# One tile's returned rows move from VectorE to ScalarE and GpSimd in the tail of a two-block layer, and three placements move ahead of the last second projection

## The chip, the cores and the metric

The kernel runs on one core of a Trainium2 chip. The metric is device time in microseconds (us) for one execution. The core has TensorE (PE in the profile; PEld is its weight load), VectorE (DVE), ScalarE (ACT), GpSimd (POOL) and SyncE (SP, which here only issues DMAs). Each engine runs its own list of instructions in order; the lists meet only through semaphores, which an engine waits for by count and which an instruction or a finished DMA raises.

## The reference, cut to what matters

Two blocks work on 512 tokens of width 1024. The change lies at the end of the second, in the mixture of experts whose result is added to the residual `x` (here called `xres`). Each token picks two of 32 experts, of hidden width 256.

```python
def hier_moe(h, ...):
    ...
    within = jnp.sum(jax.nn.one_hot(top_i, 8) * top_p[..., None], axis=1)
    combine = jax.nn.one_hot(g_idx, 4)[:, :, None] * (g_w * within)[:, None, :]   # two weights per token
    out = jnp.zeros_like(hf)
    for g in range(N_EXPERT_GROUPS):
        a = jnp.einsum('nd,edf->nef', hf, w_gate[g])
        u = jnp.einsum('nd,edf->nef', hf, w_up[g])
        act = jax.nn.silu(a) * u * combine[:, g, :, None]
        out = out + jnp.einsum('nef,efd->nd', act, w_down[g])
    return out
...
x = x + hier_moe(rmsnorm(x, ffn_norm[l]), ...)
```

## The kernel before, in words

Everything is held with tokens on the 128 partitions: `xres` has four tiles (t = 0 to 3) of 128 tokens x 1024. Up to the experts, the kernel computes dense projections, with each weight split by GpSimd into a high and a low part (`w_hi`, `w_lo`: a cast, then a subtraction). This part matters here only as a place where GpSimd and VectorE work at the same time.

**The expert steps.** The kernel calculates only the picks that were made. Experts are handled two at a time in 24 steps: 16 pairs with up to 64 rows each, and 8 overflow pairs for what did not fit. Of each step, PE computes the first projection (`project`, line 1200), ScalarE and VectorE the gate (`sa`, `act`), PE turns the result (line 1255), ScalarE copies it (`actT`, line 1811), and PE computes the second projection (`down`, line 1215). ScalarE then copies the rows to `yg`, and GpSimd scatters them by an indirect DMA into `y_scratch`, a table in memory with one row for each token's first pick (k = 0) and one for its second (k = 1).

**The tail.** The last two steps, 22 and 23 (`LAST`), don't go through `y_scratch`. ScalarE (`high`, line 1798) writes the high part of their scaled rows, and VectorE (`low`, line 2563) the low part, for each step j = 0, 1 in two halves of 512 columns, c = 0, 1. PE then puts the rows at their tokens by multiplying with one-hot matrices (`place(j, c, t)`, line 1222, two matmuls, high and low), and sums both steps in a PSUM bank for each half c and tile t: 16 placements, 32 matmuls. VectorE adds each bank to `xres` (`add_placed`, line 2575).

The rows of the other 22 steps come back meanwhile. SP issues eight loads of 512 KB (line 598), for t = 0 to 3 and in each tile for k = 0, 1, into `back`; both loads of a tile raise `back_in[t]` by 16 each, and whoever uses the tile waits for 32, so for both. `add_back(t)` (line 2569) is two VectorE instructions of 128 x 1024: `xres = back * share + xres`, where `share` is the pick's weight of each token. All its tensor inputs lie in SBUF. `low` and `add_placed` have one tensor input in PSUM and one in SBUF.

**What sets the order.** All lists are written out by hand. VectorE's in the tail is low(0,0), add_back(0) for k = 0, low(0,1), add_back(0) for k = 1, add_back(1), low(1,0), low(1,1), add_back(2), three add_placed, add_back(3), five add_placed. `placing` counts: 1 when the one-hot matrices are made, then one for each `low`. The last second projection, `down(23)`, waits for `placing` 3 (low(0,1) has read the same PSUM banks). PE then does six placements of step 22, waits for `placing` 4 (low(1,0)), and goes on. SP issues the output in eight pieces of 256 KB (line 602), each when `add_placed` of that half and tile is done, in the order c = 0, t = 0 to 3, then c = 1.

Two semaphores earlier in the kernel, `btok_done` and `bT_done`, tell SP when two buffers of the second block's scan are free; PE raises `bT_done` first.

Of the kernel before, what the change touches and what calls it, by code (L numbers as in the profile page):

```python
# [9 lines left out]
ALU = mybir.AluOpType  # L10
ACT = mybir.ActivationFunctionType
# [5 lines left out]
TT = S // P  # L17
# [171 lines left out]
def program(nc, d, out):  # L189
# [12 lines left out]
    with ExitStack() as ctx:  # L202
# [3 lines left out]
        def sem(name):  # L206
            return ctx.enter_context(nc.semaphore(name))
# [11 lines left out]
        share = sb("share", [P, 2, TT])  # L219
# [16 lines left out]
        p_part = ps[1][:, 3, P:P + 4 * PAIRS].rearrange("p (g q) -> p g q", g=4)  # L236
        p_views = [(ps[1 - i], ps[i][:, 0:2, :], ps[i][:, 2, :], ps[i][:, 3, :]) for i in range(2)]
        HOME = {0: 0, 8: 1}
        OUT_ORDER = [(c, t) for c in range(2) for t in range(TT)]

        def p_out(c, t):
# [17 lines left out]
        xres = at("xres", 0, [P, TT, D])  # L259
# [140 lines left out]
        gate_saved = [sem(f"gate_saved{i}") for i in range(2)]  # L400
        z_saved = sem("z_saved")
        acs_copied = sem("acs_copied")
        btok_done, bT_done = sem("btok_done"), sem("bT_done")
        mT_half, sz_ready, gated = sem("mT_half"), sem("sz_ready"), sem("gated")
        recip_ready, x_act, x_dve, y_act, y_dve = (sem(n) for n in ("recip_ready", "x_act", "x_dve", "y_act", "y_dve"))
        rt_step, rt_act = sem("rt_step"), sem("rt_act")
# [7 lines left out]
        turned, xT_ready, gu_done, sa_ready, act_ready = (sem(n) for n in ("turned", "xT_ready", "gu_done", "sa_ready", "act_ready"))  # L414
        act_turned, actT_ready, dn_done, y_ready = (sem(n) for n in ("act_turned", "actT_ready", "dn_done", "y_ready"))
        back_in = [sem(f"back_in{t}") for t in range(TT)]
        out_ready = sem("out_ready")
        share_saved, slots_set, placing, out_full = sem("share_saved"), sem("slots_set"), sem("placing"), sem("out_full")
        out_done = sem("out_done")
        mT_ready = sem("mT_ready")  # L420
# [46 lines left out]
        def _(sp):  # L467
# [57 lines left out]
                halves(w2, 0, Z2 + 256 * i, 256)  # L525
            halves(w2, 0, Z2 + 1536)

            sp.wait_ge(btok_done, 1)
            sp.wait_ge(z_saved, 16)
            sp.dma_start(sz[0][:], gates_dram[2]).then_inc(sz_back[0], 16)  # L530
            sp.wait_ge(bT_done, 1)
            sp.wait_ge(z_saved, 48)
            sp.dma_start(sz[1][:], gates_dram[3]).then_inc(sz_back[1], 16)
            halves(d["w_ssd_branch_2"][0], 0, 0)
# [71 lines left out]
        def _(pe):  # L606
# [456 lines left out]
            for c in range(TT):  # L1063
                tok = slice(P * c, P * (c + 1))
                for half in range(2):
                    spread(c, half)
                tokens(n=256, banks=ALL)
                pe.wait_ge(m_ready, 4 * (c + 1))
                pe.wait_ge(xd_ready, c + 1)
                s = turns.take()  # L1070
                for h in range(32):
                    for l in (slice(0, HD), slice(HD, P)):
                        last = pe.matmul(ps[s][l, h // 8, HD * (h % 8):HD * (h % 8 + 1)], decay[:, h, l], xd[:, h, :],  # L1073
                                         start=True, stop=True)
                last.then_inc(turn_full, 1)
                if c > 0:
                    pe.wait_ge(st_ready, c)
                    s = turns.take()
                    for g in range(4):
                        last = pe.matmul(ps[s][:, g, :], cT[:, g, tok], state[:, 512 * g:512 * (g + 1)], start=True, stop=True)  # L1080
                    last.then_inc(turn_full, 1)
                if c < TT - 1:
                    products(c + 1)
                    if c == TT - 2:
                        pe.drain().then_inc(bT_done, 1)
                    pe.wait_ge(xe_ready, c + 1)
                    s = turns.take(ALL)
                    for g in range(4):
                        turns.bank(g, turns.k)
                        last = pe.matmul(ps[s][:, g, :], btok[:, c, P * g:P * (g + 1)], xe[:, 8 * g:8 * (g + 1), :],  # L1090
                                         start=True, stop=True)
                    last.then_inc(turn_full, 1)
                    if c == TT - 2:
                        pe.drain().then_inc(btok_done, 1)

            tokens()

# [105 lines left out]
            def down(s):  # L1203
                if s == HALF_STEP:
                    return down_half()
                pe.wait_ge(actT_ready, s + 1)
                pe.wait_ge((spill_dn_in if spills(s) else dn_in)[s % 3], 16 * loads(s))
                if s == LAST[1]:
                    pe.wait_ge(placing, 3)
                elif s > 0:  # L1210
                    pe.wait_ge(y_ready, s)
                for c in range(2):
                    for f in range(2):
                        for h, b in zip(halves, buffers(s)):
                            last = pe.matmul(p_dn[h, c, :], actT[:, f, h], w_dn[b][:, f, 512 * c:512 * (c + 1)], start=(f == 0), stop=(f == 1))  # L1215
                    if s in LAST and c == 0:
                        last.then_inc(dn_done, 1)
                last.then_inc(dn_done, 1)
# [16 lines left out]
            for s in range(STEPS):  # L1235
                pe.wait_ge(xT_ready, s + 1)
                if s > 0:
                    pe.wait_ge(act_ready, s)
                project(s)
                if s == 0:  # L1240
                    turn_slot(1)
                    pe.wait_ge(rt_step, 5)
                    for i in range(2 * TT):
                        last = pe.matmul(p_over, hot_r[:, i, :], over_c[:, i, :], start=(i == 0), stop=(i == 2 * TT - 1))
                    last.then_inc(over_made, 1)
                if s > 0:
                    down(s - 1)
                    if spills(s + 2):
                        turn_slot(s + 2)
                pe.wait_ge(act_ready, s + 1)  # L1250
                if s == HALF_STEP:
                    last = pe.transpose(p_act[:, 0:P], act[:, 0:P], ident[:])
                else:
                    for f in range(2):
                        last = pe.transpose(p_act[:, P * f:P * (f + 1)], act[:, f:HID:2], ident[:])
                last.then_inc(act_turned, 1)
            down(STEPS - 1)
            pe.wait_ge(placing, 3)
            for c, t in OUT_ORDER[0:6]:
                place(0, c, t)  # L1260
            pe.wait_ge(placing, 4)
            for c, t in OUT_ORDER[0:4]:
                place(1, c, t)
# [8 lines left out]
        def _(pool):  # L1272
# [98 lines left out]
            for s in range(LAST[0] + 1):  # L1371
                if s + 3 < STEPS:
                    pool.wait_ge(turned, s + 1)
                    gather(s + 3)
                if spills(s + 3):
                    pool.wait_ge(gu_done, s + 1)
                    overflow_gate_up(s + 3)
                if s > 0:
                    scatter(s - 1)
                    if spills(s + 2):  # L1380
                        pool.wait_ge(dn_done, s)
                        overflow_down(s + 2)
                if s == 1:
                    pool.wait_ge(zero_set, 1)
                    for q in (pair_of(t) for t in LAST):
                        nc.gpsimd.indirect_dma_start(y_dram, bass.IndirectOffsetOnAxis(ap=out_u[:, q:q + 1], axis=0), zero[:], None,
                                                     bounds_check=2 * S - 1, oob_is_err=False).then_inc(slots_set, 16)
                if s == 10:
                    pool.wait_ge(share_saved, 16)
                    for j in range(2):  # L1390
                        nc.gpsimd.indirect_dma_start(slot_share[:, j:j + 1], None, share_dram,
                                                     bass.IndirectOffsetOnAxis(ap=share_u[:, j:j + 1], axis=0),
                                                     bounds_check=2 * S - 1, oob_is_err=False).then_inc(slots_set, 16)

        @block.scalar
        def _(act_eng):
# [403 lines left out]
            for s in range(STEPS):  # L1800
                A.wait_ge(gu_done, s + 1)
                if s > 0:
                    A.wait_ge(act_ready, s)
                n = HID // 2 if s == HALF_STEP else HID
                A.activation(sa[:, 0:n], ps[0][:, 0, 0:n], ACT.Silu).then_inc(sa_ready, 1)  # L1805
                if s - 1 in LAST:
                    high(s - 1)
                elif s > 0:
                    evacuate(s - 1)
                A.wait_ge(act_turned, s + 1)  # L1810
                A.activation(actT[:].rearrange("p f n -> p (f n)")[:, 0:n], ps[0][:, 1, 0:n], ACT.Copy).then_inc(actT_ready, 1)
            high(STEPS - 1)

        @block.vector
        def _(V):
# [761 lines left out]
            V.wait_ge(slots_set, 64)  # L2577
            V.wait_ge(dn_done, LAST[0])
            low(0, 0)
            add_back(0, (0,))  # L2580
            low(0, 1)
            add_back(0, (1,))
            add_back(1)
            for c in range(2):
                low(1, c)
            add_back(2)
            for c, t in ((0, 0), (0, 1), (0, 2)):
                add_placed(c, t)
            add_back(3)
            for c, t in ((0, 3), (1, 0), (1, 1), (1, 2), (1, 3)):  # L2590
                add_placed(c, t)


# [13 lines left out]
```

## Time and profile before

| | |
|---|---|
| median of 3 runs | 1325.99 us (1325.37 to 1327.44) |
| the profiled execution: its own time | 1328.76 us |
| its span, first to last instruction | 1327.0 us |
| PE busy | 1273.4 us (96%) |
| VectorE busy | 636.8 us (48%) |
| GpSimd busy | 736.1 us (55%) |
| ScalarE busy | 379.5 us (29%) |
| mean granted TensorE clock | 0.991 |

Times within the profile are counted from the start of its span. A row of the timeline gives start, duration, engine, line, operation, tiles and count; in brackets stands how long the engine was idle before and what ended that. Runs of like instructions are merged in one row with their count. Shares over the whole span say little about the last 25 us, where the change lies: the views are read for that stretch.

### The profile page before, as it was taken

Reading aid. Unit: us, or ns where it says so; the run is one execution under the profiler, and the core shown is the slowest. Engines: PE = TensorE matmul, PEld = TensorE weight load, DVE = VectorE, ACT = ScalarE, POOL = GpSimd, SP = SyncE. Lnnn points to the kernel's source line nnn. Section 1 sums busy time; section 2 is a strip of 40 time slices with the busy share of each in tenths; the row PEclk is TensorE's granted clock in tenths of the full one; section 3 lists DMA queues with packets and bytes.
Section 4 is the critical chain, followed back from the end, with each engine's and each line's share of the span. In section 5 each row is a group of like instructions: output and inputs, shape, how many; then the busy total and the mean of one; then the engine's idle time right before and its main releaser. Section 6 shows DMA issues by size and latency. Waiting matters only on the chain.

```text
span 1327.0 us, 19014 instructions
## 1 busy us (share of the span) xinstructions
PE 1273.4 (96%) x7444; PEld 919.6 (69%) x7444; DVE 636.8 (48%) x1030; ACT 379.5 (29%) x755; POOL 736.1 (55%) x758
## 2 busy tenths in 40 slices
PE   7899989999999999999999999899998899999997
PEld 7688868787788776888887887688877433333333
DVE  3134262438894484624855678643315432222225
ACT  5111263412332584112123643341003011111111
POOL 6566745567576401766774445866761365555530
PEclk9899999999999999999999999999999899999999
DMA  6613210442233200243222214452278299999965
GB/s 242 178 48 127 73 55 8 127 164 71 88 101 123 96 1 1 95 135 120 96 64 75 70 49 144 178 219 96 95 312 339 107 376 409 408 404 408 403 227 190
DMA packets 86558, 216.40 MB, mean 163 GB/s; under 512 B 24261, under 2 KB 33197, under 8 KB 72901
## 3 DMA queue, kind: packets, MB, share of 16 engines
q1 hardware_dynamic: 62844, 199.23, 40.7%
q0 software_dynamic: 14064, 8.45, 2.1%
q10 hardware_dynamic: 9560, 7.51, 1.8%
q8 instruction: 59, 0.97, 0.3%
q14 instruction: 31, 0.25, 0.1%
HBM read 252.85 MB, written 25.96 MB: 210 GB/s over the span
## 4 chain that ended last, share of the span: by engine, by line
PE 76%; DMA 6%; DVE 6%; POOL 3%; ACT 3%; DVEq 2%; issue 1%; ACTq 1%; POOLq 1%; SPq 0%
PE ps L184 17%; PE ps L186 17%; PE ps L185 17%; PE ps L1200 9%; PE ps L1215 4%; DMA w_gu<-w_up 3%; DMA xg<-rows_scratch,row_u 2%; POOL w_lo L1279 2%; PE ps L868 1%; ACTq L1472 1%; POOL w_hi L1276 1%; PE ps L989 1%; DVE pr L2129 1%; PE ps L1073 1%; ACT pr L1442 1%
## 5 line engine op out<-in xcount | busy, mean ns | idle before, releaser
L1276 POOL CAST w_hi<-stage 128x512 fp32r<-128x512 f32 (+1 forms) x292 | 190.8, 695 | 370.2 <-PE ps L186 361.6
L1279 POOL TENSOR_TENSOR w_lo<-stage,w_hi 128x512 fp32r<-128x512 f32 (+1 forms) x292 | 388.0, 1360 | 10.9 <-issue 0.7
L184 PE MATMUL ps<-hi,w_hi 128*128 128x512 f32 (+1 forms) x608 | 236.9, 390 | 0.5 <-ACTq L1641 0.5
L185 PE MATMUL ps<-hi,w_lo 128*128 128x512 f32 (+1 forms) x608 | 235.0, 387 | 0.0
L186 PE MATMUL ps<-lo,w_hi 128*128 128x512 f32 (+1 forms) x608 | 235.0, 387 | 0.0
L184 PE MATMUL ps<-w_hi,hi 128*128 128x512 f32 (+1 forms) x488 | 176.9, 363 | 4.9 <-POOL w_lo L1279 4.3
L185 PE MATMUL ps<-w_hi,lo 128*128 128x512 f32 (+1 forms) x488 | 175.4, 360 | 0.0
L186 PE MATMUL ps<-w_lo,hi 128*128 128x512 f32 (+1 forms) x488 | 175.2, 359 | 0.0
L1200 PE MATMUL ps<-w_gu,xT 128*64 128x512 f32 x736 | 165.4, 602 | 0.5 <-DMA w_gu<-w_up 0.4
L184 PEld LDWEIGHTS ps<-hi,w_hi 128*128 128x128 f32 x608 | 114.2, 188 | 27.0 <-issue 3.0
L186 PEld LDWEIGHTS ps<-lo,w_hi 128*128 128x128 f32 x608 | 114.2, 188 | 23.3
L185 PEld LDWEIGHTS ps<-hi,w_lo 128*128 128x128 f32 x608 | 114.2, 188 | 22.5
L1200 PEld LDWEIGHTS ps<-w_gu,xT 128*64 128x64 f32 x736 | 53.1, 138 | 95.7 <-issue 93.1
L184 PEld LDWEIGHTS ps<-w_hi,hi 128*128 128x128 f32 x488 | 92.7, 190 | 21.5 <-issue 4.0
L186 PEld LDWEIGHTS ps<-w_lo,hi 128*128 128x128 f32 x488 | 92.6, 190 | 13.7
L185 PEld LDWEIGHTS ps<-w_hi,lo 128*128 128x128 f32 x488 | 92.7, 190 | 13.3
L2478 DVE TENSOR_TENSOR xT<-ps,ffn_kp 128x1024 f32<-128x1024 f32 x24 | 29.4, 1224 | 141.0 <-PE ps L1200 125.7
L1215 PE MATMUL ps<-w_dn,actT 128*64 128x512 f32 x368 | 83.0, 592 | 1.7 <-DVE yl L2563 1.7
L1327 POOL DMA_INDIRECT xg<-rows_scratch,part_u x56 | 56.2, 1004 | 17.0 <-issue 17.0
L1215 PEld LDWEIGHTS ps<-w_dn,actT 128*64 128x64 f32 x368 | 27.5, 137 | 52.4 <-issue 52.2
L1805 ACT ACTIVATE sa<-ps 128x256 f32<-128x256 f32 (+1 forms) x24 | 9.1, 379 | 170.0 <-PE ps L1200 167.1
L1358 POOL DMA_INDIRECT y_scratch<-yg,out_u x22 | 22.2, 1011 | 63.0 <-ACT yg L1790 60.3
(483 smaller groups left out, 1756.7 us busy)
## 6 DMA issues: line engine op xcount, KB each, us to landing
stage<-w_in SPq DMA_DIRECT2D x84, 512.0 KB, 4.5
w_gu<-w_gate SPq DMA_DIRECT2D x32, 1024.0 KB, 13.4
w_gu<-w_up SPq DMA_DIRECT2D x32, 1024.0 KB, 15.5
w_dn<-w_down SPq DMA_DIRECT2D x32, 1024.0 KB, 12.4
stage<-w_out SPq DMA_DIRECT2D x16, 512.0 KB, 4.6
stage<-w_ssd_branch SPq DMA_DIRECT2D x16, 512.0 KB, 4.7
stage<-w_in SPq DMA_DIRECT2D x20, 256.0 KB, 3.0
stage<-w_attn_branch SPq DMA_DIRECT2D x8, 512.0 KB, 4.2
```

Of the source, the lines that this page charges most:

```text
L184: pe.matmul(out, x[0], w[0], start=first, stop=False)
L185: pe.matmul(out, x[1], w[0], start=False, stop=False)
L186: return pe.matmul(out, x[0], w[1], start=False, stop=last)
L868: last = pe.transpose(p_t[:, h % 2, P * kb:P * (kb + 1)], pr(b)[:, h, P * kb:P * (kb + 1)], ident[:])
L989: last = pe.matmul(s[h][:, 0:P * (n + 1)], qT2[lanes, 2 * g + h // 2, P * n:P * (n + 1)], kT2[g // 2][lanes, g % 2, 0:P * (n + 1)], start= ...
L1200: last = pe.matmul(p_gu[h], xT[:, k, h], w_gu[b][:, :, k, :], start=(k == 0), stop=(k == KC - 1))
L1215: last = pe.matmul(p_dn[h, c, :], actT[:, f, h], w_dn[b][:, f, 512 * c:512 * (c + 1)], start=(f == 0), stop=(f == 1))
L1276: nc.gpsimd.tensor_copy(hi[:, b, k, 0:n], stage[:, b, k, 0:n])
L1279: last = nc.gpsimd.tensor_tensor(lo[:, b, k, 0:n], stage[:, b, k, 0:n], hi[:, b, k, 0:n].bitcast(F32), ALU.subtract)
L1327: nc.gpsimd.indirect_dma_start(xg[s % 3][:, HID * g:HID * (g + 1)], None, quarters, bass.IndirectOffsetOnAxis(ap=part_u[:, g, q:q + 1], ax ...
L1358: nc.gpsimd.indirect_dma_start(y_dram, bass.IndirectOffsetOnAxis(ap=out_u[0:p, q:q + 1], axis=0), yg[s % 3][0:p], None, bounds_check=2 * S ...
L2478: V.tensor_tensor(xT[:], ps[0][:, 2:4, :].rearrange("p c (k t) -> p (c k) t", t=P), bc(ffn_kp[:], 2, P), ALU.mult)\
```

## The change

For tile 0, the two products `back * share` are made by ScalarE, in place and after its copy of the last `actT`. GpSimd then adds the two products, drains, and adds the sum to `xres`. VectorE leaves tile 0 out, so that its list is low(0,0), add_back(1) for k = 0, low(0,1), add_back(1) for k = 1, add_back(2), low(1,0), low(1,1), add_back(3), a wait for GpSimd, and the eight add_placed. PE does three placements of step 22 (c = 0, tiles 2, 3, 0) as soon as `placing` is 2, ahead of `down(23)`; the other three of the six stay behind it. The two scan semaphores are merged into one, which SP waits to see at 2.

```diff
+        PLACED_FIRST = ((0, 2), (0, 3), (0, 0))
...
-        btok_done, bT_done = sem("btok_done"), sem("bT_done")
+        bc_done = sem("bc_done")
...
-            sp.wait_ge(btok_done, 1)
+            sp.wait_ge(bc_done, 2)
             sp.wait_ge(z_saved, 16)
             sp.dma_start(sz[0][:], gates_dram[2]).then_inc(sz_back[0], 16)
-            sp.wait_ge(bT_done, 1)
...
+            pe.wait_ge(placing, 2)
+            for c, t in PLACED_FIRST:
+                place(0, c, t)
             down(STEPS - 1)
             pe.wait_ge(placing, 3)
             for c, t in OUT_ORDER[0:6]:
-                place(0, c, t)
+                if (c, t) not in PLACED_FIRST:
+                    place(0, c, t)
...
+            pool.wait_ge(first_scaled, 1)
+            nc.gpsimd.tensor_tensor(back[:, 0, :], back[:, 0, :], back[:, TT, :], ALU.add)
+            pool.drain()
+            nc.gpsimd.tensor_tensor(xres[:, 0, :], xres[:, 0, :], back[:, 0, :], ALU.add).then_inc(first_added, 1)
...
+            A.wait_ge(back_in[0], 32)
+            for k in range(2):
+                last = A.activation(back[:, TT * k, :], back[:, TT * k, :], ACT.Copy, scale=share[:, k, 0:1])
+            last.then_inc(first_scaled, 1)
             high(STEPS - 1)
...
             low(0, 0)
-            add_back(0, (0,))
+            add_back(1, (0,))
             low(0, 1)
-            add_back(0, (1,))
-            add_back(1)
+            add_back(1, (1,))
+            add_back(2)
             for c in range(2):
                 low(1, c)
-            add_back(2)
-            for c, t in ((0, 0), (0, 1), (0, 2)):
-                add_placed(c, t)
             add_back(3)
-            for c, t in ((0, 3), (1, 0), (1, 1), (1, 2), (1, 3)):
+            V.wait_ge(first_added, 1)
+            for c, t in OUT_ORDER:
                 add_placed(c, t)
```

## Rows read from the trace of the kernel before

**Rows 1.** Chain of waits, 1200 to 1327 us: start, duration, what
```profile
1303.11 1.74 PE ps L1215 x8
...
1305.78 0.75 DVE yl L2563
```
**Rows 2.** Timeline of VectorE in the tail
```profile
1306.45 1.27 DVE L2569 SCALAR_TENSOR_TENSOR xres<-back,share,xres 128x1024 f32<-128x1024 f32 x1
1307.80 0.75 DVE L2563 SCALAR_TENSOR_TENSOR yl<-ps,slot_share,yh 128x512 fp32r<-128x512 f32 x1
1308.46 3.99 DVE L2569 SCALAR_TENSOR_TENSOR xres<-back,share,xres 128x1024 f32<-128x1024 f32 x3
1312.53 1.41 DVE L2563 SCALAR_TENSOR_TENSOR yl<-ps,slot_share,yh 128x512 fp32r<-128x512 f32 x2
...
1318.37 2.63 DVE L2569 SCALAR_TENSOR_TENSOR xres<-back,share,xres 128x1024 f32<-128x1024 f32 x2
1321.08 3.08 DVE L2575 TENSOR_TENSOR xres<-xres,ps 128x512 f32<-128x512 f32 x5
```
**Rows 3.** Loads of `back`, by issue: count, issue ns, start; us from issue to landing
```profile
L598 SPq DMA_DIRECT2D back<-y_scratch x2: 326/384/443, 1299.8 to 1300.2; - x2
DMA to landing us min/median/max: 3.6/4.1/4.5
...
L598 SPq DMA_DIRECT2D back<-y_scratch x2: 432/432/432, 1300.7 to 1301.1; - x2
DMA to landing us min/median/max: 6.1/6.8/7.6
...
L598 SPq DMA_DIRECT2D back<-y_scratch x1: 448/448/448, 1302.4 to 1302.4; - x1
DMA to landing us min/median/max: 8.8/8.8/8.8
```
**Rows 4.** ScalarE: timeline of the tail, and one line, ns min/median/max
```profile
1307.17 0.37 ACT L1811 ACTIVATE actT<-ps 128x256 f32<-128x256 f32 x1
1310.75 0.69 ACT L1798 ACTIVATE yh<-ps,slot_share 128x512 fp32r<-128x512 f32 x1 [3.20 <-PE ps L1215]
...
L1776 ACT ACTIVATE xn<-xres,st x4: 1134/1134/1149, 1006.8 to 1009.9; 128x1024 f32<-128x1024 f32 x4
```
**Rows 5.** Lines of GpSimd and VectorE, ns min/median/max, first and last start
```profile
L1305 POOL TENSOR_TENSOR lo<-yT,hi x4: 1258/1258/1278, 177.7 to 181.4; 128x512 fp32r<-128x512 f32 x4
...
L2282 DVE TENSOR_TENSOR xtok<-xtok,sz x4: 2295/2424/3378, 841.1 to 870.3; 128x2048 f32<-128x2048 f32 x4
L1279 POOL TENSOR_TENSOR w_lo<-stage,w_hi x1: 3148/3148/3148, 841.6 to 841.6; 128x512 fp32r<-128x512 f32 x1
...
L2163 DVE SCALAR_TENSOR_TENSOR bT<-cpad,cols,bT x7: 941/1098/1778, 548.9 to 556.3; 128x512 f32<-128x512 f32 x7
```
**Rows 6.** Timelines of VectorE and GpSimd around 935 us
```profile
935.44 2.29 DVE L2307 SCALAR_TENSOR_TENSOR both<-sgb,ps 128x2048 f32<-128x2048 f32 x1 [15.53 <-PE ps L186]
...
935.54 2.29 POOL L1276 CAST w_hi<-stage 128x512 fp32r<-128x512 f32 x4 [3.42 <-PE ps L186]
```
**Rows 7.** Timeline of PE in the tail
```profile
1308.69 3.65 PE L1215 MATMUL ps<-w_dn,actT 128*64 128x512 f32 x16 [1.72 <-DVE yl L2563]
1312.28 0.50 PE L1222 MATMUL ps<-yh,place_r 128*128 128x512 f32 x1
...
1319.44 0.39 PE L1222 MATMUL ps<-yl,place_r 128*128 128x512 f32 x1
```
**Rows 8.** Output pieces, by issue: as rows 3
```profile
L602 SPq DMA_DIRECT2D out<-xres x1: 332/332/332, 1321.8 to 1321.8; - x1
DMA to landing us min/median/max: 2.0/2.0/2.0
...
L602 SPq DMA_DIRECT2D out<-xres x1: 332/332/332, 1324.2 to 1324.2; - x1
DMA to landing us min/median/max: 2.4/2.4/2.4
```

More of the change, by code:

```diff
@@ L416, in program @@
         back_in = [sem(f"back_in{t}") for t in range(TT)]
-        out_ready = sem("out_ready")
+        out_ready, first_scaled, first_added = sem("out_ready"), sem("first_scaled"), sem("first_added")
         share_saved, slots_set, placing, out_full = sem("share_saved"), sem("slots_set"), sem("placing"), sem("out_full")
@@ L1084, in _ @@
                     if c == TT - 2:
-                        pe.drain().then_inc(bT_done, 1)
+                        pe.drain().then_inc(bc_done, 1)
                     pe.wait_ge(xe_ready, c + 1)
@@ L1093, in _ @@
                     if c == TT - 2:
-                        pe.drain().then_inc(btok_done, 1)
+                        pe.drain().then_inc(bc_done, 1)
             tokens()
```

## The prediction

> **What bounds the kernel now.** I read the page's engine shares first. PE is busy nearly throughout, so a change elsewhere can only pay where PE is not what ends last. Next comes the chain of waits over the last steps. It runs on PE up to the first half of the second projection of step 22, at 1304.9, and on VectorE from 1305.78 to the last add_placed [rows 1]. So the tail is VectorE's, and VectorE's timeline tells what a microsecond there is worth [rows 2]: from 1306.45 to 1324.16 its instructions follow each other with gaps under 0.1 us. Every instruction taken from that list shortens the kernel, and every wait put into it lengthens it, one for one. Two more views show what the list leans on: the landings of the `back` loads [rows 3], and what ScalarE, GpSimd and PE do meanwhile.
>
> **The change part by part.**
>
> *Two add_backs leave VectorE.* Each takes 1.28, and the pair from 1318.37 holds the list up to 1321.08 [rows 2]. Gain 2.71.
>
> *add_back(1) stands where add_back(0) stood.* This is a new wait. Add_back(0) for k = 0 started at 1306.45 [rows 2]. Its tile had landed at 1299.8 + 3.6 = 1303.4 and 1300.2 + 4.5 = 1304.7. The loads of tile 1 were issued at 1300.7 and 1301.1 and landed at 1306.8 and 1308.7 [rows 3], and the wait is for both. Before, add_back(1) began only as the second of the three from 1308.46, so at 1309.8, and the landing was hidden. Now VectorE stands still until 1308.72 plus the time that a signal takes, 0.14 from the end of low(0,1) at 1308.55 to PE's start at 1308.69 [rows 2, 7]: 1308.86, a loss of 2.41. Behind this wait is low(0,1), for which `down(23)` waits on PE. So PE, ScalarE's next two copies and everything after shift as well. Bounds: 0, if tile 1 lands by 1306.45; a landing 1 us later costs 3.4. I take 2.41. Tile 2 landed at 1302.4 + 8.8 = 1311.2 [rows 3], before its turn in either list. Tile 3 was used without a gap at 1318.37 [rows 2], and its new turn, worked out below, is later than that.
>
> *Two products on ScalarE.* Its `actT` ends at 1307.54, and it sat idle for 3.20 until 1310.75 [rows 4]. Tile 0 has long landed. A copy with a scale of this shape takes 1.14 [rows 4], two end at 1309.82, and GpSimd sees it at 1309.96. Queued behind are the last two copies for step 23, which the later `down(23)` moves from 1310.75 to about 1313.2. Cost 0; without that cover, at most 2.3.
>
> *Two additions on GpSimd.* By themselves they are off the path. GpSimd's two-input instruction of 128x512 takes 1.258 [rows 5], so 128x1024 takes at most 2.52, two take 5.0, and `first_added` would come at 1315. VectorE's wait for it comes after 1319 in any of the cases below, so it costs nothing there. The question is what they do to VectorE. The trace does not show GpSimd beside add_back, but it shows the pair of kinds elsewhere. VectorE's product of two SBUF tensors takes 2.295 and reached 3.378 where GpSimd's subtraction ran, and that subtraction took 3.148 in place of 1.258 [rows 5]. An instruction of add_back's kind with half its elements, both tensors in SBUF, took up to 1.778 beside GpSimd [rows 5], though a whole add_back takes 1.28. The engines took turns. With one input in PSUM the two pass each other: 2.29 beside four GpSimd casts that took 2.29 together [rows 6]. So low and add_placed are free of it, and the add_backs are not. One GpSimd instruction of 1.258 held VectorE for 3.378 - 2.295 = 1.08 [rows 5], so twice as many elements hold it for 2.2 (at most 2.52).
>
> Step by step: add_back(1) for k = 0 runs from 1308.86 to 1310.13. GpSimd, ready at 1309.96, takes its turn then and holds until about 1312.3. Low(0,1) passes it, and 0.75 of the hold is covered. Add_back(1) for k = 1 would start at 1310.9 and is held 1.3, to about 1313.5. GpSimd's second addition waited for it and goes next. Add_back(2) for k = 0 comes 0.1 later and is held for about 2.0. Sum 3.3. Bounds: 0, if the two did not meet, and 2 x 2.52 = 5.0 with no cover. I take 3.3, since the nearest rows are the same kinds of instruction on the same engines.
>
> The Trainium skill, SBUF — State Buffer, section "Who interferes with whom", has a rule against this change: a VectorE instruction with two SBUF inputs and a GpSimd instruction that reads SBUF share a port, one has it for its whole instruction, and the other stands still. The rows agree on who meets whom. On the size they show a hold of 1.08 of 1.258, so a little less than the whole. By the whole instruction the sum would be 0.6 longer.
>
> *Three placements ahead of down(23).* PE's 32 placement matmuls start 0.23 apart (1312.28 to 1319.44 in 31 steps) [rows 7]. Six need 1.4, and PE was idle for 1.72 before `down(23)` [rows 7], a gap that the later low(0,1) widens to about 4. Their wait, `placing` 2, is met at 1306.5, when PE still turns `act`. Cost 0; with no gap, 1.4 on PE. It brings nothing either: the banks are then due before VectorE comes to add them. PE's last two tiles follow low(1,1) by 4 us, and VectorE adds them 6 us after it.
>
> *Eight add_placed in one go.* Their number and time stay. But their outputs now leave back to back. In the run of five before, a piece's time to landing grew from 2.0 to 2.4 [rows 8], 0.1 a piece; eight in a row end at 2.7. Cost 0.3 (0 to 0.4).
>
> *The merged scan semaphore.* PE raises the second count where it raised `btok_done`, for which SP's first load waited already; the load behind it had its condition earlier. 0.
>
> **Sum.** -2.7 + 2.4 + 3.3 + 0.3 = +3.3 us. The last add_placed then ends near 1327.2 in place of 1324.16. The profiled execution would have a span of 1330.3 and its own time 1328.76 + 3.3 = 1332.1. The runs' median lies 2.8 below the profiled time, so the forecast is 1325.99 + 3.3 = 1329.3.
>
> **The rivals.**
>
> *A: the landing costs, GpSimd does not.* -2.7 + 2.4 + 0.3 = 0, so 1326.0. For it: no row has these two instructions side by side, and the second addition could slip in during a landing wait or a low. Against it: rows 5. Chance 0.15.
>
> *B: neither costs.* Tile 1 is there in time and the engines pass each other, as was meant: -2.7 + 0.3 = -2.4 and 1323.6, not slower. It needs a landing 2.3 earlier than in this trace and the opposite of rows 5. A GpSimd addition that meets only low and add_placed would do for the second. Chance 0.07.
>
> *C: tile 1 lands early, and the additions still hold.* VectorE starts add_back(1) at 1306.45 as before, and GpSimd then stands in front of both add_back(2), for about 2.4 and 1.9: -2.7 + 4.3 + 0.3 = +1.9, 1327.9. It decides between landings of 1306.45 and 1308.7. Chance 0.08.
>
> *D: GpSimd goes first.* If tile 1 lands after GpSimd is ready at 1309.96 (1.2 later than here), the first addition runs ahead of add_back(1) and so of low(0,1), with no low to cover it. The wait is then 3.6 or more, and the hold moves to add_back(1) for k = 0: 3.6 + 4.1 - 2.7 + 0.3 = +5.3, 1331.3. Chance 0.08.
>
> **How the numbers follow.** The forecast has 0.62. Its own range is from +2.0 to +4.6 (hold 2 x 1.08 to 2 x 2.52 in part, landing 0.6 to either side): 1328.0 to 1330.6. A measurement of this kernel tells 0.2% from no change, 2.65 us. Of the forecast's 0.62, 0.17 stays below that. Slower: 0.45 + 0.08 (D) = 0.53. Within: 0.17 + 0.15 (A) + 0.08 (C) = 0.40. Faster: 0.07 (B, in part). For 8 in 10 the range goes from A's time, a little under it, to just short of D's: 1325.8 to 1331.0.
>
> **What would show each step.** In the changed profile, the first add_back should start near 1308.9 after an idle stretch of some 2.3 us ended by a DMA. Low(0,1) should end near 1310.9 and `down(23)` start near 1311.1. Two of the six add_backs should last some 2.5 to 3.3 in place of 1.28, or start late by as much, while GpSimd's two additions run from about 1310 to 1315.7. The wait for `first_added` should show no idle time. The last add_placed should end near 1327.2, and its output take 2.7. The prediction is wrong if all six add_backs last 1.28 (A), if the first starts at 1306.5 (C, with B), or if GpSimd's first addition starts before the first add_back (D).

## The result, and the profile after

The changed kernel is slower. Its median is 1330.25 us (7 runs, 1329.41 to 1333.48) against 1325.99 for the kernel before (7 runs), a ratio of 1.0035 (95% interval 1.0024 to 1.0045). The forecast was 1329.3, with a range of 1325.8 to 1331.0. Timed a second time, beside other runs, it had 1328.37 against 1325.89: 1.0022 (1.0010 to 1.0034). The two intervals overlap, and +2.5 to +4.3 us is what the measurement can say.

The trace tells where it went. First VectorE's timeline in the tail of the changed kernel, the counterpart of [rows 2]: start, duration, line, operation, count; in brackets the idle time before and what ended it. Lines 2576, 2582 and 2588 are low, add_back and add_placed.

```profile
1304.64 0.75 DVE L2576 SCALAR_TENSOR_TENSOR yl<-ps,slot_share,yh 128x512 fp32r<-128x512 f32 x1 [1.79 <-ACT yh L1807]
1306.23 1.28 DVE L2582 SCALAR_TENSOR_TENSOR xres<-back,share,xres 128x1024 f32<-128x1024 f32 x1 [0.84 <-DMA back<-y_scratch]
1307.59 0.75 DVE L2576 SCALAR_TENSOR_TENSOR yl<-ps,slot_share,yh 128x512 fp32r<-128x512 f32 x1
1308.25 5.93 DVE L2582 SCALAR_TENSOR_TENSOR xres<-back,share,xres 128x1024 f32<-128x1024 f32 x3
1314.26 1.41 DVE L2576 SCALAR_TENSOR_TENSOR yl<-ps,slot_share,yh 128x512 fp32r<-128x512 f32 x2
1315.59 2.63 DVE L2582 SCALAR_TENSOR_TENSOR xres<-back,share,xres 128x1024 f32<-128x1024 f32 x2
1320.49 4.87 DVE L2588 TENSOR_TENSOR xres<-xres,ps 128x512 f32<-128x512 f32 x8 [2.27 <-POOL xres L1402]
```

Three things are new. There is an idle stretch of 0.84 that a DMA ended, so the first add_back starts 1.59 after low(0,0) where it started 0.67 after it [rows 2]. The next three add_backs take 5.93, where three in a row took 3.99 [rows 2]. And VectorE waits 2.27 for GpSimd's second addition. Against that stand the two add_backs that are gone.

The stretch from the start of low(0,0) to the end of the last add_placed was 18.38 before (1305.78 to 1324.16) [rows 1, 2]. It is 20.72 now (1304.64 to 1325.36). The sum: 18.38 - 2.71 + 0.92 + 1.94 + 2.2 = 20.7. Its terms are the two add_backs that are gone, the later first add_back (1.59 for 0.67), the longer three (5.93 for 3.99), and the wait of 2.27 less the usual gap of 0.07 to 0.14.

GpSimd in the same stretch, and its drain, the instruction that makes the second addition wait for the first (line 1401; ns min/median/max, first and last start):

```profile
1308.57 3.17 POOL L1400 TENSOR_TENSOR back<-back 128x1024 f32<-128x1024 f32 x1 [11.18 <-ACT back L1823]
1317.13 3.32 POOL L1402 TENSOR_TENSOR xres<-xres,back 128x1024 f32<-128x1024 f32 x1 [5.39 <-issue]
...
L1401 POOLq DRAIN  x1: 8515/8515/8515, 1308.5 to 1308.5; - x1
```

The first addition ends at 1311.74. The drain behind it, begun at 1308.5, lasts 8.5 and so ends at 1317.0; the second addition starts only then. "Issue" means that the profile shows nothing for which it waited. The second addition then runs into the last add_back, which ends at 1318.22.

At the outputs, the last of the eight pieces takes 2.6 to land, 0.2 more than before [rows 8]:

```profile
L602 SPq DMA_DIRECT2D out<-xres x1: 333/333/333, 1325.4 to 1325.4; - x1
...
DMA to landing us min/median/max: 2.6/2.6/2.6
```

So this one trace explains +2.5 between low(0,0) and the end. When low(0,0) starts differs by several us from execution to execution (1300.0 to 1305.8 in the traces of this study). What was changed ahead of it is small: a semaphore, and in one run each a drain on GpSimd and the order of the loads. Hence the table below compares the stretch.

### The profile page after: what moved, and what is told of

It reads as the page before. It is cut to its first block, busy times and chain, and to the rows that moved or that the text cites. A ratio compares the mean times of both kernels' runs of the same rounds, so it can differ in the third digit from the quotient of the medians.

```text
span 1328.4 us, 19015 instructions
## 1 busy us (share of the span) xinstructions
PE 1274.3 (96%) x7444; PEld 919.3 (69%) x7444; DVE 637.3 (48%) x1028; ACT 382.0 (29%) x757; POOL 743.6 (56%) x760
## 4 chain that ended last, share of the span: by engine, by line
PE 75%; DMA 6%; DVE 5%; POOL 4%; issue 3%; ACT 3%; DVEq 1%; POOLq 1%; ACTq 1%; SPq 0%
PE ps L184 17%; PE ps L186 17%; PE ps L185 17%; PE ps L1200 9%; PE ps L1215 4%; DMA xg<-rows_scratch,row_u 3%; POOL w_lo L1283 2%; DMA w_gu<-w_up 2%; PE ps L868 1%; POOL w_hi L1280 1%; ACTq L1481 1%; PE ps L989 1%; DVE pr L2142 1%; PE ps L1073 1%; PE ps L1191 1%
```

## The experiments

The theory was that three things eat the 2.71: the landing of tile 1, GpSimd's additions beside add_back, and GpSimd's second addition coming late because of the drain. The main rivals were that the additions are harmless and the landing is all, and that PE's placements or its clock have a part. All runs, with the stretch from low(0,0) to the last add_placed; each ratio is to the kernel before as timed beside that run (medians 1325.27 to 1326.05), and each stretch is read from one trace:

| run | stretch us | median us | ratio to before (95%) |
|---|---|---|---|
| before | 18.38 | 1325.99 | |
| changed, first time | 20.72 | 1330.25 | 1.0035 (1.0024 to 1.0045) |
| changed, again | 21.09 | 1328.37 | 1.0022 (1.0010 to 1.0034) |
| semaphore for the drain | 21.10 | 1328.29 | 1.0020 (1.0009 to 1.0031) |
| early drain | 20.53 | 1329.40 | 1.0029 (1.0017 to 1.0042) |
| no additions | 16.83 | 1325.08 | 0.9994 (0.9983 to 1.0006) |
| placements only | 18.38 | 1326.47 | 1.0002 (0.9990 to 1.0014) |
| additions late | 20.39 | 1327.65 | 1.0011 (0.9997 to 1.0025) |
| tile 1 loaded first | 19.74 | 1328.27 | 1.0019 (1.0004 to 1.0034) |
| PE kept busy | 21.09 | 1327.99 | 1.0023 (1.0009 to 1.0037) |
| one product | 17.11 | 1323.25 | 0.9979 (0.9965 to 0.9994) |
| PE adds | 16.84 | 1323.67 | 0.9981 (0.9968 to 0.9994) |

**A semaphore in place of the drain.**

```diff
-            nc.gpsimd.tensor_tensor(back[:, 0, :], back[:, 0, :], back[:, TT, :], ALU.add)
-            pool.drain()
+            nc.gpsimd.tensor_tensor(back[:, 0, :], back[:, 0, :], back[:, TT, :], ALU.add).then_inc(first_scaled, 1)
+            pool.wait_ge(first_scaled, 2)
```

> The changed kernel, with the drain between GpSimd's two additions replaced by a semaphore that the first addition raises and the second waits for. In the changed kernel the drain ended 5.3 us after the first addition, the second then started 5.4 us late, and VectorE waited 2.3 for it. If the drain itself is what takes the 5.3 us (theory 1: it settles something left by the indirect DMAs; theory 2: it cannot finish while VectorE's two-input instructions have the port), the second addition starts within 0.3 us of the first one's end, plus at most one add_back of 1.28 in front of it, the wait for first_added goes, and a second add_back is held instead, for 1.9 to 2.2 us: about 0 to -0.5 us against the changed kernel, so 1329.5 to 1330.3. If the second addition itself is late to be dispatched (theory 3), the gap of 5.4 stays, and so does the time. The rival on the whole sum, that GpSimd and VectorE do not meet, expects all add_backs at 1.28 and 1328.

VectorE's three add_backs, and both additions:

```profile
1306.68 7.65 DVE L2582 SCALAR_TENSOR_TENSOR xres<-back,share,xres 128x1024 f32<-128x1024 f32 x3
...
1306.21 2.34 POOL L1400 TENSOR_TENSOR back<-back 128x1024 f32<-128x1024 f32 x1 [11.17 <-ACT back L1823]
1308.64 3.25 POOL L1402 TENSOR_TENSOR xres<-xres,back 128x1024 f32<-128x1024 f32 x1
```

The gap is gone: the first addition ends at 1308.55, the second starts at 1308.64. Now both fall beside add_backs, which take 7.65 in place of 3.99, 3.66 more. The wait for `first_added` is gone too. The stretch is 0.4 longer than the changed kernel's first one: what the drain's delay no longer costs, the second hold and a longer landing (1.62 of idle time) do. So the drain's delay is gone as expected, but not the 0 to 0.5 that it was to give back, and the median, 1328.29, lies below the 1329.5 to 1330.3 expected. Theory 3, a late dispatch, falls.

**An early drain.**

```diff
+            pool.drain()
             pool.wait_ge(first_scaled, 1)
```

> The changed kernel, with one more drain on GpSimd, right after its last indirect DMA and ahead of its wait for ScalarE, where it has 9 us of idle time. If the drain's length is a debt of the indirect DMAs that is paid once (theory 1), the early drain takes it, the second drain ends 0.1 to 0.3 us after the first addition, and VectorE's wait for first_added goes: the profile looks as in the run with the semaphore, 1329.5 to 1330.3. If it is the port (theory 2) or the dispatch (theory 3), the drain between the additions is as long as before, some 5 us past the first addition, and the time is that of the changed kernel, 1330.3.

The two drains (lines 1399 and 1402), and the additions:

```profile
L1399 POOLq DRAIN  x1: 6528/6528/6528, 1295.5 to 1295.5; - x1
...
L1402 POOLq DRAIN  x1: 3271/3271/3271, 1307.9 to 1307.9; - x1
...
1307.91 3.17 POOL L1401 TENSOR_TENSOR back<-back 128x1024 f32<-128x1024 f32 x1 [11.17 <-ACT back L1824]
1311.22 3.16 POOL L1403 TENSOR_TENSOR xres<-xres,back 128x1024 f32<-128x1024 f32 x1
```

The early drain runs to 1302.0, 5.3 past the last scatter, which ended at 1296.73. The second ends at 1311.2, 0.1 after the first addition. So the 5.3 is a debt left by what GpSimd did before, paid by the next drain and only once, and VectorE, idle for most of the early drain, does not cause it. Theory 2 falls. Theory 1 stands in so far as the debt is paid once; that the indirect DMAs leave it is argued from the place, since no run left them out. Both additions fall beside add_backs again, which take 7.87 for 3.99.

**No additions.** GpSimd's two additions are left out and the drain stays; tile 0 lacks its returned rows.

> The changed kernel without GpSimd's two additions, so that tile 0 lacks its returned rows; ScalarE's two products and all waits stay. If the additions cost by holding the port and by the late first_added, all six add_backs take 1.28 and the wait for first_added is under 0.1: what is left is -2.7 for the two add_backs, the landing wait (0.9 in the changed kernel's trace, 2.4 in that of before) and 0.2 to 0.3 for the output queue, so -1.6 to 0 against the kernel before: 1324.4 to 1326.0, some 4 below the changed kernel. If the landing wait is the main loss and the additions are harmless, it stays within 1 us of the changed kernel.

```profile
1303.92 1.29 DVE L2580 SCALAR_TENSOR_TENSOR xres<-back,share,xres 128x1024 f32<-128x1024 f32 x1 [1.01 <-DMA back<-y_scratch]
...
1305.95 3.99 DVE L2580 SCALAR_TENSOR_TENSOR xres<-back,share,xres 128x1024 f32<-128x1024 f32 x3
...
L1400 POOLq DRAIN  x1: 5287/5287/5287, 1306.0 to 1306.0; - x1
```

The three add_backs take 3.99 again, and the stretch is 16.83: 18.38 - 2.71 + 1.1 for the landing. The changed kernel's 20.72 is 3.9 more: the two losses to the additions, 1.94 and 2.2, less 0.2 by which its landing was earlier. The drain, with no addition ahead of it and 11 us after the last scatter (1294.91), still takes 5.29: neither the additions nor the passing of time make or settle the debt.

**Placements only**, on the kernel before, with the merged semaphore.

> The kernel before, with only the three placements ahead of the last second projection and the merged scan semaphore. Expected 0: PE's six matmuls lie in the 1.7 us for which it waited, and nothing asks for the banks earlier: 1325.99 within 0.1%. The rival, that the placements push the last projection back, expects the projection to start up to 1.4 us later and the end with it.

```profile
1306.87 3.65 PE L1215 MATMUL ps<-w_dn,actT 128*64 128x512 f32 x16 [0.33 <-DVE yl L2567]
```

The stretch is 18.38, to the hundredth that of before. PE's idle time ahead of the last projection went from 1.72 [rows 7] to 0.33, and the projection starts 0.15 after low(0,1) ends, where it was 0.14. The placements and the semaphore are worth nothing that these runs can show, either way.

**Additions late.** They wait for the last add_back; tile 0 is added and sent last.

```diff
-            pool.wait_ge(first_scaled, 1)
+            pool.wait_ge(first_scaled, 2)
...
             add_back(3)
-            V.wait_ge(first_added, 1)
-            for c, t in OUT_ORDER:
+            V.drain().then_inc(first_scaled, 1)
+            for c, t in ADD_ORDER:
+                if (c, t) == (0, 0):
+                    V.wait_ge(first_added, 1)
                 add_placed(c, t)
```

> As the run with the semaphore, but GpSimd's two additions also wait until VectorE's last add_back is done, and tile 0's two add_placed (and its output) come last, after the wait for first_added. VectorE then runs only add_placed (one input in PSUM, one in SBUF) beside GpSimd. If the loss is that two SBUF inputs of VectorE and GpSimd's reads exclude each other, all six add_backs take 1.28, the eight add_placed 0.68, and GpSimd's additions 2.35 each. From the start of low(0,0) to the end of the last add_placed (18.38 before, 20.72 in the changed kernel, 21.10 with the semaphore, 16.83 without the additions) it takes 12.0 to the last add_back, 4.8 for the additions, 1.3 for two add_placed: 18.1, give or take 0.5 for the landing; about 1326.0. Rival: any work of GpSimd on SBUF slows any work of VectorE there: add_placed then take 1.5 to 3 and the stretch over 20.

All add_backs by ns min/median/max, six add_placed beside the two additions, and PE's last projection:

```profile
L2583 DVE SCALAR_TENSOR_TENSOR xres<-back,share,xres x6: 1276/1284/1286, 1302.4 to 1312.8; 128x1024 f32<-128x1024 f32 x6
...
1314.21 3.68 DVE L2589 TENSOR_TENSOR xres<-xres,ps 128x512 f32<-128x512 f32 x6 [0.17 <-issue]
...
1314.21 2.38 POOL L1401 TENSOR_TENSOR back<-back 128x1024 f32<-128x1024 f32 x1 [21.50 <-DVEq L2601]
1316.68 2.35 POOL L1403 TENSOR_TENSOR xres<-xres,back 128x1024 f32<-128x1024 f32 x1
...
1304.63 5.35 PE L1216 MATMUL ps<-w_dn,actT 128*64 128x512 f32 x16 [2.09 <-DVE yl L2577]
```

The mechanism is as expected: no add_back over 1.29, six add_placed in 3.68 (0.60 apart, as before), and additions of 2.38 and 2.35. So here add_placed, with one SBUF input, and GpSimd pass each other; add_back, with two, does not. The stretch was missed, 20.39 for 18.1, and with it the median, 1327.65 for about 1326.0. The landing took 0.5 of that, and 1.6 are two waits of VectorE for ScalarE, behind a last projection that took 5.35 in place of 3.65. PE's clock shows why:

```profile
1302.60:1304.60 2.00, 0.00 (x0) 0.00 (x0) 1.93 (x3) 1.20 (x2) 0.00 (x0) 1.00 1.02 418
1304.60:1306.60 2.00, 1.97 (x6) 0.72 (x8) 1.93 (x2) 0.00 (x0) 0.00 (x0) 0.65 0.81 324
1306.60:1308.60 2.00, 2.00 (x8) 0.83 (x6) 1.72 (x2) 0.68 (x1) 0.00 (x0) 0.50 0.02 6
1308.60:1310.00 1.40, 1.40 (x8) 0.33 (x5) 0.75 (x1) 0.01 (x1) 0.00 (x0) 1.00 0.00 0
```

(Stretch, length, busy time of PE, weight loads, VectorE, ScalarE, GpSimd, granted clock, DMA share, GB/s.) After 2.09 us without a matmul the projection began at a granted clock of 1.00; during it the clock fell to 0.50, the level of 1.2 GHz, and came back before its end.

**Tile 1 loaded first**, on the version with the semaphore.

```diff
-            for t in range(TT):
+            for t in (1, 0, 2, 3):
```

> As the run with the semaphore, but SP issues the loads of tile 1 ahead of those of tile 0. If VectorE's idle time before the first add_back (1.62 in that run, 0.84 in the changed kernel) is the landing of tile 1, it is gone, low(0,1) runs 0.7 after low(0,0) ends or when its high part is there, and the last projection starts 0.9 to 1.7 earlier. ScalarE's products wait for tile 0 instead and end up to 1.6 later. The stretch from low(0,0) to the last add_placed goes from 21.1 to 19.4, at most 20.4 if the additions, moved later, hold two add_backs in full (2 x 2.2): about 1326.6 to 1327.6. Rival: the idle time is not the landing, and stays.

```profile
1300.67 1.27 DVE L2582 SCALAR_TENSOR_TENSOR xres<-back,share,xres 128x1024 f32<-128x1024 f32 x1
...
1304.25 6.45 DVE L2582 SCALAR_TENSOR_TENSOR xres<-back,share,xres 128x1024 f32<-128x1024 f32 x2 [0.29 <-DMA back<-y_scratch]
```

The first add_back starts 0.66 after low(0,0) and the last projection 2.91 after it, as in the kernel before: the idle time was tile 1's landing. The additions moved onto both add_back(2), which take 6.45 in place of 2.63, 3.82 more. The stretch is 19.74, inside the expected bounds, so the hold alone costs more than the 2.71 that the change saves. The median, 1328.27 against 1325.27 beside it, was expected at 1326.6 to 1327.6; its interval covers that.

**The changed kernel again, and with PE kept busy** by `idle(ps[1][:, 2, 0:P], 10)` after the three placements.

> The changed kernel itself, for a second trace and more times. Its first trace explains 2.5 us of the 4.3 between the medians (2.34 from low(0,0) to the last add_placed, 0.2 at the outputs). If the rest is the spread of few runs, the difference of the medians shrinks to 2 to 3.5 (1327.5 to 1329). If the changed tail is longer in other executions, as in the run with late additions, where PE's granted clock was 0.50 to 0.65 during the last projection after 2.1 us of idle time, it stays at 4 or more. In the second trace: the first add_back waits 0.8 to 2.4 for its DMA, one or two add_backs are held to 3.2, the drain after the first addition ends some 5 late, and VectorE waits 2 or more for first_added.

> The changed kernel, with ten idle transposes of the identity on PE between the three placements and the last projection, some 1.4 us that fill PE's wait there. If a lower granted clock after that idle time adds to the changed kernel in part of its executions, the median falls by 0.5 to 1.5 against the changed kernel timed beside it. If not, it stays within 0.5 of it, or is up to 0.3 slower where the last projection is ready before the transposes end.

VectorE's add_backs and both additions in the second trace of the changed kernel:

```profile
1303.01 1.28 DVE L2582 SCALAR_TENSOR_TENSOR xres<-back,share,xres 128x1024 f32<-128x1024 f32 x1 [1.95 <-DMA back<-y_scratch]
...
1305.04 5.34 DVE L2582 SCALAR_TENSOR_TENSOR xres<-back,share,xres 128x1024 f32<-128x1024 f32 x3
...
1311.78 4.61 DVE L2582 SCALAR_TENSOR_TENSOR xres<-back,share,xres 128x1024 f32<-128x1024 f32 x2
...
1304.24 2.33 POOL L1400 TENSOR_TENSOR back<-back 128x1024 f32<-128x1024 f32 x1 [11.18 <-ACT back L1823]
1311.96 3.34 POOL L1402 TENSOR_TENSOR xres<-xres,back 128x1024 f32<-128x1024 f32 x1 [5.39 <-issue]
```

Here the landing costs 2.03 (1303.01 lies 2.70 after low(0,0), for 0.67). One add_back is held 1.35 (5.34 for 3.99), and another 1.98 (4.61 for 2.63). The drain is as late as in the first trace, but nobody waits for it, since VectorE is later. The second hold falls on add_back(3), and PE's windows (last section) show no load moving then: the DMA share is 0.00 from 1312 to 1316. The sum 18.38 - 2.71 + 2.03 + 1.35 + 1.98 is 21.03, and the stretch 21.09. The expected wait of 2 or more for `first_added` did not come. With PE kept busy the median is 0.4 lower, within the 0.5 that was to mean no effect, and the stretch is the same 21.09. In both traces the granted clock was 1.00 through the last projection: PE's wait there has no part that these runs can show.

**One product**, meant to beat both. Only tile 0's second product goes to ScalarE, GpSimd makes one addition after the last add_back, and tile 0 is added last; no drain.

```diff
-            add_back(0, (1,))
...
+            A.activation(back[:, TT, :], back[:, TT, :], ACT.Copy, scale=share[:, 1, 0:1]).then_inc(first_scaled, 1)
...
+            pool.wait_ge(first_scaled, 2)
+            nc.gpsimd.tensor_tensor(xres[:, 0, :], xres[:, 0, :], back[:, TT, :], ALU.add).then_inc(first_added, 1)
```

> A version meant to beat both: only tile 0's second product goes to ScalarE, and GpSimd makes one addition, xres + product, after VectorE's last add_back, with tile 0's add_placed last; add_back(0) for k = 0 stands in its old place after low(0,0), so that nothing waits for tile 1. No drain on GpSimd. Expected: seven add_backs at 1.28, no idle time on VectorE over 0.3, the stretch from low(0,0) to the last add_placed 18.38 - 1.36 = 17.0, and 0.2 more for the output queue: 1.1 below the kernel before, 1324.9. If GpSimd and add_placed collide, the addition takes over 3 and VectorE waits for it: 1326 or more.

```profile
1303.53 5.35 DVE L2579 SCALAR_TENSOR_TENSOR xres<-back,share,xres 128x1024 f32<-128x1024 f32 x4
...
1313.08 4.88 DVE L2585 TENSOR_TENSOR xres<-xres,ps 128x512 f32<-128x512 f32 x8 [0.17 <-issue]
...
1313.09 2.38 POOL L1401 TENSOR_TENSOR xres<-xres,back 128x1024 f32<-128x1024 f32 x1 [19.48 <-DVEq L2597]
```

The addition takes 2.38 beside add_placed and nothing waits for it. The stretch is 17.11 for an expected 17.0, the ratio 0.9979 (0.9965 to 0.9994): faster than both kernels. The median fell by 2.0, though, where 1.1 was expected and the stretch explains 1.27. The executions also had a higher mean granted clock than those of before beside them, 0.9939 against 0.9925, so not all of the 2.0 need be the tail's.

**PE adds** one more product, tile 1's second.

```diff
+            for c in range(2):
+                pe.matmul(p_out(c, 1), ident[:], back[:, TT + 1, 512 * c:512 * (c + 1)], start=False, stop=False)
```

> As the run with one product, but tile 1's second product is also scaled by ScalarE and then added by PE, with two full-precision matmuls with the identity into the two banks of tile 1, between the placements of step 22 and the wait for low(1,0). Six add_backs are left. PE's idle time there covers the two matmuls if each takes under 1.3. Expected: the stretch from low(0,0) to the last add_placed about 16.2 (15.7 by VectorE's count, some 0.5 of waiting for PE's last banks): 1324.0 to 1324.3. Rival: PE becomes the last, each matmul takes 2 or more, and the stretch is 17 or longer, no better than with one product.

```profile
1308.20 2.64 DVE L2585 SCALAR_TENSOR_TENSOR xres<-back,share,xres 128x1024 f32<-128x1024 f32 x2 [1.17 <-DMA back<-y_scratch]
...
1311.08 1.88 PE L1268 MATMUL ps<-back,ident 128*128 128x512 f32 x4
```

PE's two matmuls (recorded as four) take 1.88 together, and VectorE never waits for PE's banks. But the list is now so short that add_back(2) comes ahead of tile 2's landing and stands 1.17. The stretch is 16.84 for 16.2, and the time no better than with one product: most of the gain of 1.28 turned into a DMA wait.

## Why the prediction was right, step by step

*Two add_backs leave: -2.71.* Right. Without the additions the stretch differs from 18.38 by that and the landing alone.

*The landing of tile 1: +2.41.* The mechanism was right, and loading tile 1 first removes it. Its size was too large: 0.92 in the first trace of the changed kernel, 2.03 in the second, and 0.92 to 1.88 in the other five in which VectorE waits. The loads are issued at the same distance ahead of low(0,0) in each (the first 5.97 or 5.98), so what varies is the time that they take to land, and one trace of before gave a landing later than all seven.

*GpSimd's hold on add_back: +3.3.* Right in size in the second trace, 1.35 and 1.98 for the expected 1.3 and 2.0, though the second hold fell on add_back(3) and not on add_back(2); a little small in the three runs without a late drain, 3.66, 3.88 and 3.82. In the first trace one addition held VectorE for 1.94. The other met the last 1.1 us of add_back(3), which it did not hold (2.63 for two), and then a VectorE that stood waiting for it. The additions cost 4.1 there all the same, the rest by another way, which is the next step.

*The wait for `first_added`: 0.* This step failed in the first trace, with 2.2. I had given GpSimd's drain no time, and it takes 5.3 behind the indirect DMAs. By the forecast the second addition would end near 1315.7, 5.7 after GpSimd was ready; it started at 1317.13, 8.6 after the first. The failure cost the sum little, because the late addition held no add_back there: 1.94 + 2.2 stands where I had 1.3 + 2.0 + 0. But neither addition fell where I had put it. The first held add_back(2) and not add_back(1), since VectorE had been earlier by the landing, and the second ran into the end of add_back(3).

*ScalarE's products: 0.* Right: two in 2.18, done 2.06 before ScalarE's next work.

*Three placements and the semaphore: 0.* Right, with a run of their own.

*Eight pieces of output: +0.3.* Right in kind; the last landed in 2.6, so 0.2.

*The sum: +3.3.* That it came so close is in part luck. By the first trace the landing was 1.5 too large and the additions, with the wait that they caused, 0.8 too small; the two errors cancel in part, and +2.5 is left. In the second the landing was 0.4 too large, and the rest fits.

Of the rivals, A (harmless additions) and B (nothing costs) are refuted by the held add_backs, C (early landing) was not seen in a trace, and its hold, forecast at 4.3, is what the run with tile 1 first shows, at 3.82. D's order, GpSimd ahead of the first add_back, was not seen either.

What stays open: why the two measurements of the changed kernel differ by 1.8 us, of which their traces explain nothing: the one from the slower measurement has the shorter stretch, by 0.4. The intervals overlap, and the start of the tail varies more than that. The granted clock goes with it: the seven executions of the first measurement had a mean of 0.9894, the twelve of the second 0.9912, and of the 23 executions of the kernel before beside the second, the fastest (1321.92) had 0.995 and the slowest (1328.72) 0.989. What sets it is not shown.

## What to carry to other kernels

Before work is moved from VectorE to GpSimd, look at the inputs of what VectorE does meanwhile: with two in SBUF the engines took turns here, and the move gave VectorE back 2.71 and took 3.3 to 4.1, its wait included. Beside instructions with an input in PSUM, an addition held nothing, and one alone was done before it was needed; of two, VectorE still waited 1.17 for the end. When a list of instructions is shortened or reordered, compare each load's landing with the new time of its first use: a load that was just in time becomes a wait, and it also holds what stands behind it in the list.

## What the runs showed of the hardware that I had not expected

A drain on GpSimd behind indirect DMAs ended 5.3 us late, though the last scatter had ended 11 us before the first addition began, and the next drain ended 0.1 after the addition ahead of it. A semaphore between the two instructions did the same ordering in 0.1. No run shows what the drain settles.

PE's last projection after its idle stretch in the semaphore run (first line) and in the second trace of the changed kernel, with the windows of the latter (columns as above); and a placement of the semaphore run:

```profile
1306.91 3.65 PE L1215 MATMUL ps<-w_dn,actT 128*64 128x512 f32 x16 [2.05 <-DVE yl L2576]
...
1305.27 3.65 PE L1215 MATMUL ps<-w_dn,actT 128*64 128x512 f32 x16 [2.38 <-DVE yl L2576]
...
1304.00:1306.00 2.00, 0.73 (x4) 0.40 (x6) 1.93 (x3) 0.15 (x1) 1.76 (x1) 1.00 0.98 397
1306.00:1308.00 2.00, 2.00 (x12) 0.83 (x10) 1.93 (x2) 0.68 (x1) 0.58 (x1) 1.00 0.16 59
...
1312.00:1314.00 2.00, 2.00 (x11) 1.60 (x10) 1.93 (x2) 0.00 (x0) 2.00 (x1) 1.00 0.00 0
1314.00:1316.00 2.00, 2.00 (x10) 1.43 (x8) 2.00 (x1) 0.00 (x0) 1.31 (x1) 1.00 0.00 0
...
1315.80 0.63 PE L1222 MATMUL ps<-yl,place_r 128*128 128x512 f32 x1
```

PE's granted clock fell to 0.50 behind an idle stretch of 2.09 in the run with late additions. It stayed at 1.00 behind one of 2.05 in the semaphore run and behind a longer one, 2.38, in the second trace of the changed kernel; both last projections took 3.65. So the length of the idle stretch alone does not tell. Behind 3.06 in the semaphore run, 3.28 with the early drain and 3.41 with tile 1 first, placements ran at 0.50 and took 0.63 in place of 0.39; VectorE waited for none of them.
